# Token turns by groups of four tiles, wide affine steps, and modulation rows spread over the heads' steps

### What is the reference?

```python
sc, scc = silu(c), silu(c_ctx)
mx = split(sc @ w_mod + b_mod, 6)        # six modulation rows of 1024: shift, scale, gate, shift, scale, gate
mc = split(scc @ w_mod + b_mod, 6)       # of these, rows 0 and 1 are used, for the context tokens
px = (rms_norm(x, pre_mix_g) * (1 + mx[1]) + mx[0]) @ w_in
pc = (rms_norm(ctx, pre_mix_g) * (1 + mc[1]) + mc[0]) @ w_in
mix_x = mixer_output(px, pc)             # 4 heads of a two-way gated recurrence, and a convolution of 31 taps; @ w_out
x = x + mx[2] * rms_norm(mix_x, post_mix_g)
hx = (silu(h @ w_gate) * (h @ w_up)) @ w_down   # h = rms_norm(x, pre_ffn_g) * (1 + mx[4]) + mx[3]
x = x + mx[5] * rms_norm(hx, post_ffn_g)
```

### What was edited?

Group by group (four tiles, four tiles, the two context tiles), the tokens are turned with a diagonal matrix of their scale as the moving operand, so the scaling needs no pass of its own; one bank holds 512 token columns of one of eight blocks. ScalarE writes the rounded high part from the bank, VectorE the full value from the same bank, and VectorE and GpSimd take turns at the low part. Both modulation sets that the tokens need are loaded ahead of all token tiles. The turns of group one stand ahead of the first two projection units, those of the other groups behind them; units 1 and 2 change places. Of the other four modulation sets, two remain in the first step (16 weighted rows, two after each of units 1 to 8), and rows 4 and 5 go to the second and third step, one weighted row after each of units 3, 5, ... 17; their sums over the partitions stand at a step's last unit.

```diff
...
 TORD = list(range(CT, NT)) + list(range(CT))
+GROUPS = [range(0, 4), range(4, 8), range(8, 10)]
+XBANK = [0, 1, 2, 4, 6, 3, 5, 7] + [3 + r % 5 for r in range(16)]
...
+UNITS[1], UNITS[2] = UNITS[2], UNITS[1]
 UNITS.insert(-1, (NTILE - 1, "vt", 0))
...
-CHUNKS_AFTER = [4, 4, 4, 4, 4, 4, 4, 4]
-TAPS_FIRST = [0, 0, 0, 0, 0, 0, 0, 0, 3, 3, 3, 3, 3, 3, 2, 2, 2, 2, 2, 2]
+CHUNKS_FIRST = [0, 2, 2, 2, 2, 2, 2, 2, 2]
+CHUNK_LATE = [3, 5, 7, 9, 11, 13, 15, 17]
+TAPS_FIRST = [0, 0, 0, 1, 1, 1, 1, 1, 1, 3, 3, 3, 3, 2, 2, 2, 2, 2, 2, 0]
 TAPS_AFTER = [0, 0, 0, 0, 1, 1, 1, 1, 3, 2, 4, 4, 3, 3, 3, 3, 0, 1, 0, 0]
 assert sum(TAPS_FIRST) == sum(TAPS_AFTER) == TAPS - 1
-assert sum(CHUNKS_AFTER) == 4 * KT
+assert sum(CHUNKS_FIRST) == 2 * KT and len(CHUNK_LATE) == KT
...
         xst = sb("xst", [P, NT, DM], offset=W0)
-        xfull = sb("xfull", [P, 2, KT, P], offset=W0 + 40960)
+        xfull = sb("xfull", [P, 4, BANK], offset=W0 + 40960)
         vrow = sb("vrow", [P, P], offset=W0 + 49152)
         trow = sb("trow", [P, 4 * P], offset=W0 + 49152 + 512)
         junk = sb("junk", [P, DM], offset=W0 + 49152 + 2560)
         mask32 = sb("mask32", [P, LEVELS, P], offset=W0 + 49152 + 2560 + 4096)
         mraw = sb("mraw", [P, KT, DM], offset=spot["cat"])
         mrow = sb("mrow", [P, 2, BANK], offset=A0 + 32768)
-        macc = sb("macc", [P, 4, DM], offset=spot["K"])
+        macc = sb("macc", [P, DM], offset=spot["K"])
         vT = sb("vT", [P, 2, BANK], offset=RAW0 + RAW * 2 * DM * 4)
+        diag = sb("diag", [P, 8, P], offset=RAW0 + RAW * 2 * DM * 4)
...
-        CHUNK_AT = [1, 2, 3, 5, 6, 7]
+        CHUNK_AT = [1, 2, 5, 6, 7]
         NCH = len(CHUNK_AT)
...
             return n * 6 + (8 + j)
+        def x_part(i):
+            g, k = i // KT, i % KT
+            t0, n = TORD[GROUPS[g][0]] * P, len(GROUPS[g]) * P
+            a = 1 if g == 2 else 0
+            return (slice(t0, t0 + n), bank[XBANK[i]][:, 0:n], xfull[:, i % 4, 0:n],
+                    gain[:, k, a:a + 1], mod[:, 0, k, a:a + 1])
...
-            load_mod(0)
-            for t in range(2):
-                load_x(t)
-                load_tile(0, t)
-            load_mod(1)
-            for t in range(2, NT):
+            def load_late(s, k):
+                sp.wait_ge(mod_used, s * KT + (KT + k))
+                sp.dma_start(mraw[:, 7, :].rearrange("p (o n) -> p o n", o=1),
+                             wm[bass.ds(sp.snap(s + 3), 1), k].rearrange("o p n -> p o n")).then_inc(late_in, 16)
+            for n in range(2):
+                load_mod(n)
+            for t in range(NT):
+                if t in (2, 4):
+                    load_tile(0, t // 2 - 1)
                 load_x(t)
             load_tile(0, 2)
-            for c in range(4 * KT):
-                if c in (12, 18, 24):
-                    load_tile(0, c // 6 + 1)
+            for c in range(2 * KT):
+                if c in (10, 12):
+                    load_tile(0, c // 2 - 2)
                 load_chunk(c)
+            load_tile(0, 5)
+            load_tile(1, 0)
             load_tile(0, 6)
-            with sp.Fori(1, HEADS) as s:
-                for p in range(NTILE):
-                    load_tile(s, p)
+            with sp.Fori(1, HEADS - 1) as s:
+                load_tile(s, 1)
+                load_tile(s, 2)
+                load_late(s, 0)
+                load_tile(s, 3)
+                load_tile(s, 4)
+                load_late(s, 1)
+                load_tile(s, 5)
+                for k in range(2, 5):
+                    load_late(s, k)
+                load_tile(s, 6)
+                load_tile(s + 1, 0)
+                for k in range(5, KT):
+                    load_late(s, k)
+            for p in range(1, NTILE):
+                load_tile(HEADS - 1, p)
...
-            def mod_sum(n):
-                pe.wait_ge(mod_used, (n - 1) * KT)
+            def mod_sum(s, src, out):
+                pe.wait_ge(mod_used, s * KT + 2 * KT)
                 for j in range(KT):
-                    ins = mm(bank[LBASE + n - 2][:, j:j + 1], macc[:, n - 2, j * P:(j + 1) * P], ones[:, 0:1], True, True)
+                    ins = mm(out[:, j:j + 1], src[:, j * P:(j + 1) * P], ones[:, 0:1], True, True)
                 ins.then_inc(mod_turned, 1)
+            def turn_x(i):
+                g, k = i // KT, i % KT
+                if k == 0:
+                    pe.wait_ge(xn_ready, GROUPS[g][-1] + 1)
+                if i == 5:
+                    pe.wait_ge(mod_done, 2)
+                earlier = [j for j in range(i) if XBANK[j] == XBANK[i]]
+                if earlier:
+                    pe.wait_ge(x_hi, earlier[-1] + 1)
+                    pe.wait_ge(x_full, earlier[-1] + 1)
+                for c, t in enumerate(GROUPS[g]):
+                    ins = mm(bank[XBANK[i]][:, c * P:(c + 1) * P], xst[:, t, k * P:(k + 1) * P], diag[:, t % 8, :],
+                             True, True)
+                ins.then_inc(xp_full, 1)
             pe.wait_ge(cols_done, 2)
-            for n in range(2):
-                for k in range(KT + 1):
-                    mod_step(n, k)
-            def turn_x(t):
-                pe.wait_ge(xn_ready, t + 1)
-                for half in range(2):
-                    n = 2 * t + half
-                    if n >= 4:
-                        pe.wait_ge(xp_free, n - 3)
-                    for k in range(4):
-                        kk = half * 4 + k
-                        ins = pe.transpose(bank[LBASE + n % 4][:, k * P:(k + 1) * P], xst[:, t, kk * P:(kk + 1) * P],
-                                           ident[:])
-                    ins.then_inc(xp_full, 1)
+            for k in range(KT + 1):
+                mod_step(0, k)
+            for k in range(KT + 1):
+                mod_step(1, k)
+            for i in range(5):
+                turn_x(i)
...
+                if u == NUNIT - 1 and row:
+                    mod_sum(s, cat[:, 3], b[:, 2 * P:])
                 if kind == "vt":
...
                     for k in range(KT):
+                        if first(s) and u in (0, 2, 4):
+                            i = u // 2 * KT + k
+                            pe.wait_ge(lo_pool if i % 2 else lo_dve, i // 2 + 1)
                         ins = product(b[:, 0:wd_], w(k), [hT[:, q, k, t0:t0 + wd_] for q in range(2)],
...
-            for t in range(7):
-                turn_x(t)
-            pe.wait_ge(h_lo, 4)
+            for i in range(5, KT):
+                turn_x(i)
             project(0, 0)
-            for t in range(7, NT):
-                turn_x(t)
-            for u in range(1, NUNIT):
-                if u == 1 or u == 4:
-                    pe.wait_ge(h_lo, 8 if u == 1 else NT)
+            project(0, 1)
+            for i in range(KT, 3 * KT):
+                turn_x(i)
+            for u in range(2, NUNIT):
                 project(0, u)
-            pe.wait_ge(xp_free, 2 * NT)
-            pe.wait_ge(mod_done, 2)
-            for n in range(2, 6):
-                mod_sum(n)
-            pe.wait_ge(mod_done, 6)
-            with pe.Fori(1, HEADS) as s:
+                if u == 13:
+                    mod_sum(-1, macc[:], bank[LBASE])
+            def pe_step(s, row):
                 for u in range(NUNIT):
-                    project(s, u)
+                    if u == (NUNIT - 1) % GRING:
+                        pe.wait_ge(mod_done, s + 3)
+                    project(s, u, row)
                     for i in PE_STEPS[u]:
                         use(s - 1, i)
+            pe.wait_ge(mod_done, 3)
+            with pe.Fori(1, HEADS - 1) as s:
+                pe_step(s, True)
+            pe_step(HEADS - 1, False)
             pe.wait_ge(gemm_act, (HEADS + 1) * N_GACT)
...
-            mod_rows(0)
-            for t in range(2):
+            def part_hi(i):
+                sl, src, _, scale, shift = x_part(i)
+                act.wait_ge(mod_done, 2)
+                act.wait_ge(xp_full, i + 1)
+                act.activation(hT[:, 0, i % KT, sl], src, ACT.Identity, scale=scale, bias=shift).then_inc(x_hi, 1)
+            for n in range(2):
+                mod_rows(n)
+            for t in range(4):
                 x_rms(t)
-                head_hi(0, t)
-            mod_rows(1)
-            for t in range(NT):
-                if t + 2 < NT:
-                    x_rms(t + 2)
-                act.wait_ge(xp_free, 2 * t + 2)
-                act.activation(hT[:, 0, :, TORD[t] * P:(TORD[t] + 1) * P], xfull[:, t % 2], ACT.Copy).then_inc(h_hi, 1)
+            for i in range(KT):
+                part_hi(i)
+                if i == 2:
+                    head_hi(0, 0)
+            for t in range(4, 8):
+                if t == 5:
+                    head_hi(0, 1)
+                x_rms(t)
+            for i in range(KT, 2 * KT):
+                part_hi(i)
+                if i % KT in (3, 5):
+                    x_rms(7 + i % KT // 2)
+            for i in range(2 * KT, 3 * KT):
+                part_hi(i)
...
```

(120 more changed lines are left out.)

### What does the profiler show before the change?

The page is one execution under the profiler, slowest core; times in us unless marked ns, Lnnn a source line. Parts: engine busy times, 40 slices in busy tenths (PEclk is TensorE's granted clock), DMA queues, the critical chain, the costliest instruction groups (busy, mean ns, idle before and its releaser), DMA issues. The chain is left out here.

```text
span 1451.1 us, 17647 instructions
## 1 busy us (share of the span) xinstructions
PE 1375.9 (95%) x6725; PEld 1148.5 (79%) x6725; DVE 778.6 (54%) x1020; ACT 377.3 (26%) x562; POOL 324.2 (22%) x135
## 2 busy tenths in 40 slices
PE   6699899999999997898989999999999999999998
PEld 1588788888888886687768888888888888888876
DVE  2899969769778879818721313232232313232227
ACT  3521222132232234616631121111111121111112
POOL 1522111021111124503524122122122122122110
PEclk9699799999999998999999999999999999999999
DMA  9384110110010010004321111101101111101132
GB/s 370 155 284 165 29 30 16 30 44 28 29 43 29 14 68 34 1 25 164 136 68 29 50 39 58 58 31 57 57 29 58 49 39 57 58 30 57 51 124 116
DMA packets 94704, 101.94 MB, mean 70 GB/s; under 512 B 3118, under 2 KB 77091, under 8 KB 94658
## 3 DMA queue, kind: packets, MB, share of 16 engines
q1 hardware_dynamic: 94658, 101.32, 20.5%
HBM read 92.92 MB, written 8.39 MB: 70 GB/s over the span
## 5 line engine op out<-in xcount | busy, mean ns | idle before, releaser
L1238 POOL TENSOR_TENSOR slot<-slotraw,slot 128x1024 fp32r<-128x1024 f32 x66 | 160.5, 2442 | 522.2 <-ACT slot L1174 313.8
L561 PE MATMUL bank<-h2Ta,slot 128*128 128x512 f32 x1056 | 247.5, 394 | 5.2 <-POOL slot L1238 4.9
L561 PE MATMUL bank<-slot,mid 128*128 128x512 f32 x1056 | 242.9, 391 | 1.8 <-POOL slot L1238 1.8
L561 PEld LDWEIGHTS bank<-h2Ta,slot 128*128 128x128 f32 x1056 | 200.4, 190 | 47.8 <-POOL slot L1238 5.3
L561 PEld LDWEIGHTS bank<-slot,mid 128*128 128x128 f32 x1056 | 199.3, 189 | 43.8 <-POOL slot L1238 2.2
L561 PE MATMUL bank<-cathi,slot 128*128 128x512 f32 x704 | 220.2, 389 | 0.0
L1419 DVE SCALAR_TENSOR_TENSOR cat<-conv_u,taps,cat 128x784 f32 (+29 forms) x120 | 150.6, 1255 | 12.6 <-DVE cat L1419 6.2
L561 PEld LDWEIGHTS bank<-cathi,slot 128*128 128x128 f32 x704 | 132.1, 188 | 27.7 <-issue 0.3
L561 PE MATMUL bank<-hT,ringb 128*128 128x512 f32 (+1 forms) x672 | 149.1, 378 | 0.4 <-DVE cat L1402 0.4
L1694 DVE TENSOR_TENSOR mid<-bank,sgm 128x512 f32<-128x512 f32 x44 | 30.4, 692 | 221.7 <-ACT sgm L1189 221.7
L1719 DVE TENSOR_TENSOR arena<-bank,arena 128x512 f32<-128x512 f32 x144 | 99.5, 691 | 90.0 <-PE bank L561 89.5
(11 more groups left out here) (171 smaller groups left out, 1516.7 us busy)
## 6 DMA issues: line engine op xcount, KB each, us to landing
mraw<-in_w_mod SPq DMA_DIRECT2D x48, 512.0 KB, 7.0
slotraw<-in_ffn_w_gate SPq DMA_DIRECT2D x22, 512.0 KB, 3.7
slotraw<-in_ffn_w_up SPq DMA_DIRECT2D x22, 512.0 KB, 3.8
slotraw<-in_ffn_w_down SPq DMA_DIRECT2D x22, 512.0 KB, 3.9
ringinb<-in_w_in SPq DMA_DIRECT2D x12, 512.0 KB, 3.6
xst<-in_x SPq DMA_DIRECT2D x8, 512.0 KB, 13.7
ringina<-in_w_in SPq DMA_DIRECT2D x8, 512.0 KB, 4.7
ringinc<-in_w_in SPq DMA_DIRECT2D x8, 512.0 KB, 4.7
```

The costliest lines, as they stand in the source:

```text
L561: return pe.matmul(o, l, r, start=start, stop=stop, skip_group_check=True)
L1238: return pool.tensor_tensor(lo, full, hi.bitcast(F32), ALU.subtract)
```

### How fast was the old version?

| | before |
|---|---|
| median of 3 runs | 1452.11 us (1450.2 to 1452.63) |
| the profiled execution, its own time | 1452.88 us |
| its span in the profile | 1451.1 us |
| TensorE busy | 1375.9 us, 95% of the span |
| VectorE busy | 778.6 us, 54% |
| ScalarE busy | 377.3 us, 26% |
| GpSimd busy | 324.2 us, 22% |
| modulation rows loaded | 48 of 512 KB, 7.0 us median to landing |

### What happened to the run time?

The edit cost 0.94% of the run time.

| | before | changed |
|---|---|---|
| median | 1451.87 us | 1464.38 us (1462.87 to 1469.63) |
| ratio to before | | 1.0094, 95% interval 1.0068 to 1.0121 |
| span of the profiled execution | 1451.1 us | 1467.8 us |
| TensorE busy | 1375.9 us | 1388.5 us |
| VectorE busy | 778.6 us | 764.6 us |

The change made the kernel 12.5 us slower, where 12 us less had been forecast. The profiled execution of the changed kernel took 1469.63 us, 5 us more than the median: the spans of its other three are 1461.0 to 1462.7 us. By the output projection TensorE stands 13.02 us behind the kernel before (the same wait there ends at 620.87 instead of 607.85 us); the other 3.7 us of this one execution come later, and their cause stays open.

A forecast was written before the change was run, and what follows sets the result against it. TensorE, busy 95% of the span, was taken to bound the kernel. Front 7 plus first step 14.4, minus 3 for later sums and 6 for late rows, gave 12.4 us won: 1440 us, range 1430 to 1450.

The forecast's parts named there:

- The first step wins 14.4 us: End of the first step: two sums remain and VectorE does 16 weighted rows less, ending before TensorE; 14.4 us won.
- The front: Work ahead of the third projection: modulation weights back to back, wider affine steps; it begins near 71 us, 7 us won.
- VectorE's four rows ahead of TensorE's wait for the recurrence's states: Second and third step: four rows, 6.5 us, fall ahead of that wait, partly in idle time; 3 us lost a step.
- The rows behind it meet a VectorE with room: Second and third step: the rows behind the wait for the states meet a VectorE with room; no loss counted.
- The way to the other side: VectorE's 26 us in second and third step all reach TensorE, front wins nothing: 1467 us; slower had chance 0.08.

### Why was the prediction wrong?

The forecast was 12 us faster; 12.5 us slower was measured. The main cause: the modulation rows that moved into the second and third step (the late rows, eight weighted rows a step for sets 4 and 5) cost 20.5 us there, where 6 us had been forecast. Without their loads and weighted rows the changed kernel took 1443.86 instead of 1464.38 us, while taking them out of the first step won 14.9 us. And it is mostly not VectorE's time for them: with the same rows in the same steps, order alone brought 18.9 us back (1445.46 us; 1.3 us of this may be a difference between rounds, as the kernel before took 1450.47 instead of 1451.87 us there). That order made two short waits of TensorE at the steps' borders, each with a lowered clock behind it:

- *The last row.* All late rows pass through one load buffer. The eighth row stood two units behind the seventh, but VectorE was late and ready for both within 2.2 us, so the load, issued when the buffer came free, was seen almost in full: VectorE idle 3.08 us, TensorE's sum waiting 2.97 us, and the next unit at 8.2 instead of 5.7 us. With the same rows in the same buffer, only the last ones one to two units earlier, the kernel took 1453.77 us, 10.6 us less. A second buffer, 4 KB a partition, wasn't tried: the kernel's allocation leaves 504 bytes a partition free.
- *The taking of the sum.* At the start of a step VectorE takes the summed row from the bank that TensorE's second unit of the step needs. This instruction of 0.16 us stood behind 10.9 us of recurrence passes: TensorE waited 2.52 us in the second step of the changed kernel. With the last rows earlier it waited 2.53 and 2.71 us in the second and third; taking the sum behind the first two passes instead gave 1445.46 us, 8.3 us less again.

The profiled executions show how much of this belongs to the late rows. From the start of the second step to the end of TensorE's wait for VectorE behind the fourth, the changed kernel took 408.6 us, 400.6 with the last rows earlier, 390.7 with the sum taken early too, 387.9 without late rows, and the kernel before 383.8. The two moves won 8.0 and 9.9 us by these single executions, 10.6 and 8.3 by the medians. So order won 17.9 of the 20.7 us that the late rows added. Some 4 of the 17.9 were no cost of the late rows: the sum of set 3 is taken at the same place in the second step, and without late rows TensorE waits 2.53 us for it too and runs the unit behind it in 7.33 instead of 5.7 us. By this estimate order made some 14 of the late rows' 20.7 us, and some 7 are left, most of them at the wait for the states (below).

Point by point:

- *The first step wins 14.4 us, because half of its rows and of its sums leave it.* Right: 14.9 us, and the two sums that stay take 1.84 us each. VectorE ends there with TensorE (159.7 and 159.6 us) and not ahead of it, but TensorE does not wait for it. With the rows and their sums put back and the new front kept, that gain was gone: the stretch took 98.7 instead of 78.7 us, the kernel 1457.30 us.
- *The front, the work ahead of the third projection unit, wins 7 us.* This step failed too: the front won nothing. The third projection unit starts at 80.97 instead of 77.82 us; in three more profiled executions with the same front it starts at 78.79, 79.27 and 82.18 us, so by how much it is late is not settled by one. The estimate had the turns held only by the chain of the groups and put the wait for the context tiles at nothing. The trace shows TensorE idle for 5.84 us before these tiles' turns, because their sums of squares stood between group two's blocks on ScalarE and their scales behind all of these blocks on VectorE. With both ahead, that unit starts at 73.40 us and the kernel took 1457.73 us, 6.7 us less. So 4.4 us of the 7 were there to be had.
- *VectorE's four rows ahead of TensorE's wait for the recurrence's states cost 3 us a step.* Right in size: the wait grew from 1.70 to 3.31 us, and the stretch from the projection unit ahead of it to the unit behind it from 12.8 to 16.0 us, since some of the matmuls behind the wait ran at a lowered clock (0.50 granted from 392 to 394 us, where the kernel before has 1.00 throughout).
- *"The rows behind it meet a VectorE with room", and so cost nothing.* This is the step that failed. VectorE has idle time there, but a row's cost to TensorE is set by when it is complete: its load waits for a buffer, its sum stands in TensorE's fixed order, and the sum's taking stands in VectorE's. Of these three places in an order none was in the forecast. Its price of a row was even too high: 1.634 us, the mean in the first 220 us of the kernel before; the late rows took 1.27 us.
- *The way to the other side: all of VectorE's time for the rows reaches TensorE and the front wins nothing, 1467 us.* It comes near the 1464.38 us, but by luck: with all of that VectorE time kept and only its order changed, the kernel took 1445.46 us.

With the three moves of order together (last rows earlier, sum taken early, context scales ahead) the kernel took 1439.54 us, 0.9922 of the kernel before and 10.9 us less than its 1450.47 us in the same rounds. So most of the gain that had been forecast was there to be had; the order of instructions gave it all back and more. The wait for the states is still 3.3 us in the second and third step of that kernel.

The Trainium skill, "PSUM — Partial Sum Buffer", section "Engine vs sequencer instructions", says that the queues of ScalarE, VectorE and GpSimd are strictly first in, first out. The trace agrees: the 0.16 us instruction, whose input had been there since 159.6 us, ran at 171.06 us, 10.9 us after the first pass ahead of it began.

### What carries over to other kernels?

When work is moved to fill an engine's idle time, price its whole chain: when the buffer of its load comes free, who stands ahead of each short link on every engine, and which wait of the bounding engine its end meets. A stream through a single buffer needs its last pieces early: here the last one showed nearly its whole load time, as its consumer was late and came to two in a row. A short instruction that frees a bank or signals the bounding engine goes ahead of long passes that nobody waits for yet.

### What did the runs show of the hardware?

The waits of 2.5 to 3 us at the steps' borders cost TensorE 1.6 to 2.1 times their length. After the 2.97 us wait the sum took 2.52 and the 24 matmuls of the next unit 8.18 us; without that wait they took 1.84 and 5.72 us. Granted clock by stretch, changed kernel, start of the third step (busy us of TensorE, its weight loads, VectorE, ScalarE, GpSimd; then the granted clock, the share of DMA, GB/s):

```profile
294.00:304.00 10.00, 10.00 (x45) 8.32 (x45) 9.12 (x7) 4.58 (x6) 2.65 (x1) 0.75 0.03 13
304.00:314.00 10.00, 9.52 (x54) 8.37 (x53) 3.75 (x5) 3.49 (x5) 2.39 (x1) 1.00 0.00 0
```

TensorE is busy in all of the first 10 us and yet has 0.75 of its clock: it runs at 1.2 GHz in a part of them and at 2.4 GHz in the rest. In stretches of 2 us the granted clock is 1.00 from 290 to 292 us, 0.50 from 294 to 298 and 1.00 again from 300 us on; the wait had ended at 291.07 us. Behind the 1.70 us wait for the states in the kernel before it stays at 1.00 (384 to 392 us). The Trainium skill, "TensorE: Matmul & The Clock Gate", section "Part 1: The HAM clock gate", describes it so: the lower rate is the default, and activity lifts it. The trace agrees: the clock fell after TensorE had stood idle, and rose again while it was busy.

VectorE and GpSimd got in each other's way here. The two passes over F took 3.91 us while GpSimd split a weight tile in 2.40 us (161.91 and 162.74 us above), and 1.80 us at 425.72 us, where GpSimd stood still:

```profile
425.72 1.80 DVE L1534 TENSOR_SCALAR F<-F,lb 128x1280 f32<-128x1280 f32 x2
...
428.65 2.62 POOL L1302 TENSOR_TENSOR ringb<-ringinb,ringb 128x1024 fp32r<-128x1024 f32 x1 [6.69 <-ACT ringb L984]
```

The Trainium skill, "SBUF — State Buffer", section "Terms", tells of a pair of ports that the two engines share and that one of them holds for a whole instruction; the trace agrees, as the 2.11 us of difference are close to GpSimd's 2.40.
